# Weight tiles of a streamed decoder layer: from columns of one wide DRAM matrix to one piece of DRAM per tile

## The chip, the cores and the metric

The kernel runs on all 8 cores of one Trainium2 chip, one program on each core, with no exchange between them. A core has TensorE (PE; PEld is its weight load), VectorE (DVE), ScalarE (ACT), GpSimd (POOL), the issuing engine SyncE (SP), and 16 DMA engines. The metric is the device time of the slowest core in microseconds (us); less is better.

## The reference

One decoder layer on 256 positions with 1024 channels, all in float32: conditioning, sparse attention in three branches, and a SwiGLU channel mixer.

```
mod = silu(c) @ ada_w + ada_b                       # six vectors of 1024
h = modulate(rms_norm(x, w_mix), shift_m, scale_m)
x = x + g_m * nsa_mixer(h)                          # compressed, selected and window attention, gated, then w_out
h = modulate(rms_norm(x, w_ffn), shift_f, scale_f)
x = x + g_f * ((silu(h @ w_gate) * (h @ w_up)) @ w_down)   # hidden width 2816
```

## The kernel before

Four groups of two cores share the work: a group owns 64 of the 256 positions, and the two cores of a group own one half of the output channels each. To avoid any exchange, each core computes all that it needs, so each core reads nearly all weights: 69.5 MB of float32.

**The stream.** The host packs all the weights of a core into one DRAM tensor, `stream`, in the order in which the core uses them. The list `PLAN` has 74 tiles: 63 of 128 x 2048 floats (1 MB), one of 128 x 384 (192 KB, the `gates`), and at the end 10 `down_end` tiles of 128 x 512 (256 KB). `stream` is a matrix of 128 rows, one for each SBUF partition, with a pitch of `PITCH` = 134,720 floats, which is 538,880 bytes (526.25 KiB). Tile n is the columns from `STREAM_AT[n]` on. A partition's part of a 1 MB tile is one block of 8,192 bytes, and the blocks of neighbouring partitions lie 526.25 KiB apart.

**The ring.** SBUF holds `NSLOT` = 14 slots of 8 KB per partition. SP walks through `PLAN` (lines 302 to 317). For tile n it waits until the tile that had the slot before, n - 14, is used up (semaphores `used`, `v_used`, `mod_used`), and then issues the transfer at L317 into slot n % 14. For 18 of the last tiles it also waits (L315, `landed_first`) until an earlier tile has landed, so that only about three large tiles are in the queue at a time. All these transfers go through SP's queue and are spread over the 16 DMA engines.

**The order of work.** First DVE turns the `mix` tiles into modulation vectors (L560) while PE multiplies `ck` and `v` tiles (L796). Then come the queries, the compression of keys (L870, L614), and the attention steps (L913, L674, L451, L458, L924), during which DVE also works off the `ffn_mod` and `gm` tiles (L560). Then `w_out`, and the channel mixer in three rounds of gate and up tiles and at last the `down` tiles (all matmuls of 64 rows at L772). The end is a few short DVE operations (L750 to L757) and two stores of the result. The host function `lay_out` fills `stream`, and no device time is spent in it.

Of the kernel before, what the change touches and what calls it, by code (L numbers as in the profile page):

```python
# [24 lines left out]
P = 128  # L25
# [26 lines left out]
NSLOT = 14  # L52
# [13 lines left out]
def head_of(i, hp, t):  # L66

    return (2 * (i // 2) + hp) * HG + 2 * (i % 2) + t
# [30 lines left out]
def landed_first(n):  # L99

    name, j, _ = PLAN[n]
    if name == "down_end":
        return n - (j + 3 if j < 4 else j + 2 if j < 7 else j + 1 if j == 7 else 7 if j == 8 else 6)
    return n - 3 if name in ("gate2", "up2") or name == "down" and j else None


STREAM_AT = [sum(width for _, _, width in PLAN[:n]) for n in range(len(PLAN) + 1)]
PITCH = STREAM_AT[-1] + 64 - STREAM_AT[-1] % 128 + 128
TILE_AT = {(name, n): at for at, (name, n, _) in enumerate(PLAN)}


# [13 lines left out]
def trunk_kernel(nc, dram):  # L125
    with ExitStack() as ctx:
        def sem(name):
            return ctx.enter_context(nc.semaphore(name))
# [17 lines left out]
        def sb(name, shape):  # L146
            return at(name, shape, region(sized(shape)))

        ring = sb("ring", [P, NSLOT, SLOT])
# [87 lines left out]
        slot_in = [sem(f"slot_in{i}") for i in range(NSLOT)]  # L237
# [38 lines left out]
        def done(name):  # L276

            return max(at_n for (n, _), at_n in USED_AT.items() if n == name) + 1
# [20 lines left out]
        @block.sync  # L299
        def _(sp):  # L300
            sp.dma_start(x_nat[:, 0, :], dram["x_nat"][0:P, :]).then_inc(x_in[0], 16)
            for n, (name, j, width) in enumerate(PLAN):
                if n >= NSLOT:

                    before = PLAN[n - NSLOT][0:2]
                    if before[0] == "v":
                        sp.wait_ge(v_used, before[1] + 1)
                    elif before[0] in MODS:
                        sp.wait_ge(mod_used, MOD_AT[before] + 1)
                    else:  # L310
                        sp.wait_ge(used, USED_AT[before] + 1)
                if landed_first(n) is not None:

                    m = landed_first(n)
                    sp.wait_ge(slot_in[m % NSLOT], 16 * (m // NSLOT + 1))  # L315
                at = STREAM_AT[n]
                sp.dma_start(ring[:, n % NSLOT, 0:width], dram["stream"][:, at:at + width]).then_inc(slot_in[n % NSLOT], 16)  # L317
            sp.wait_ge(out_ready, 1)
            sp.dma_start(dram["result"][:, P:2 * P], out_sb[:, P:2 * P]).then_inc(out_done, 16)
            sp.wait_ge(out_done, 32)  # L320
# [756 lines left out]
def lay_out(inputs):  # L1077

    a = {n: np.asarray(w) for n, w in inputs.items()}
    ada, ada_b, w_in, w_out = a["ada_w"][0], a["ada_b"][0], a["nsa_w_in"][0], a["nsa_w_out"][0]  # L1080

    def tiles(w, per):

        k = w.shape[0] // P
        return np.ascontiguousarray(w.reshape(k // per, per, P, -1).transpose(0, 2, 1, 3).reshape(k // per, P, -1))

    def columns(vec):

        return vec.reshape(-1, P).T

    heads = [[head_of(i, hp, t) for i in range(NBLK) for hp in range(2)] for t in range(2)]
    q_cols = np.concatenate([np.arange(h * DK, h * DK + DK) for t in range(2) for h in heads[t]])
    gate_cols = np.array([QD + 6 * KV + br * H + h for t in range(2) for br in range(3) for h in heads[t]])
    out_rows = np.concatenate([np.arange(h * DK, h * DK + DK) for pr in range(NP) for i2 in range(2) for t in range(2)
                               for h in (head_of(2 * pr + i2, hp, t) for hp in range(2))])
    f_rows = np.concatenate([np.arange(FT * t + P * b, FT * t + P * b + P) for b in range(NFB) for t in range(2)])
    kv_cols = {"c": (0, 1), "k": (2, 4), "v": (3, 5)}
    kv_cols = {n: np.concatenate([np.arange(QD + KV * j, QD + KV * j + KV) for j in js]) for n, js in kv_cols.items()}
    cw1 = a["nsa_cmp_w1"][0].reshape(2, 2, STRIDE, DK, P).transpose(0, 1, 3, 2, 4).reshape(2, P, STRIDE * P)
    cmp_pos = a["nsa_cmp_pos"][0].reshape(2, 2, STRIDE, DK).transpose(1, 3, 0, 2).reshape(P, 2 * STRIDE)  # L1100
    cmp_w2 = a["nsa_cmp_w2"][0].transpose(1, 0, 2).reshape(P, 2 * DK)
    qk = np.tile(a["nsa_qk_norm"][0].T, (2, 1))
    slopes = np.array([[2.0 ** (-8.0 * (head_of(m // 2, m % 2, t) + 1) / H) for m in range(STEPS)] for t in range(2)], np.float32)

    shared = {"cw1": np.ascontiguousarray(cw1)}
    by_half = []
    for half in range(HALVES):
        own = [512 * half + 256 * t + np.arange(256) for t in range(2)]
        other = [512 * (1 - half) + 256 * t + np.arange(256) for t in range(2)]
        order = np.concatenate([own[0], other[0], own[1], other[1]])  # L1110
        own = np.concatenate(own)
        w_in_rows = w_in[order]
        m = dict(shared)

        mod_cols = {"mix": (D + order, order), "ffn_mod": (4 * D + order, 3 * D + order)}
        mod_cols = {n: np.stack([w.reshape(KD, P) for w in cols], 1).reshape(-1) for n, cols in mod_cols.items()}
        mod_cols.update(gm=2 * D + order, gf=5 * D + own)
        for name, cols in mod_cols.items():
            m[name] = tiles(ada.T[cols], 2)
        m["ck"] = tiles(w_in_rows[:, np.concatenate([kv_cols["c"], kv_cols["k"]])], 2)  # L1120
        m["v"] = tiles(w_in_rows[:, kv_cols["v"]], 4)
        m["q"] = tiles(w_in_rows[:, q_cols], 2)
        m["gates"] = tiles(w_in_rows[:, gate_cols], KD)
        m["w_out"] = tiles(w_out[out_rows][:, order], 2)
        for name, w in (("gate", a["ffn_w_gate"][0][order]), ("up", a["ffn_w_up"][0][order])):
            for r, n in enumerate(ROUNDS):
                n0 = sum(ROUNDS[:r])
                by_k = tiles(np.concatenate([w[:, FT * t + n0:FT * t + n0 + n] for t in range(2)], 1), KD)[0]
                m[f"{name}{r}"] = by_k.reshape(P, -1, SLOT).transpose(1, 0, 2)
        down = a["ffn_w_down"][0][f_rows][:, own]  # L1130
        m["down"], m["down_end"] = tiles(down[0:4 * NDOWN * P], 4), tiles(down[4 * NDOWN * P:], 1)
        m["x_nat"] = np.ascontiguousarray(a["x"][0][:, order])
        m["table"] = [columns(a["c"][0]), columns(a["norm_mix_w"][0][order]), columns(a["norm_ffn_w"][0][order]),
                      *(columns(ada_b[mod_cols[n]]) for n in ("mix", "ffn_mod", "gm", "gf")), qk, cmp_pos, cmp_w2]
        stream = np.zeros((P, PITCH), np.float32)
        for n, (name, j, width) in enumerate(PLAN):
            stream[:, STREAM_AT[n]:STREAM_AT[n] + width] = m[name][j]
        m = {"stream": stream, **{n: m[n] for n in ("x_nat", "table")}}
        by_half.append(m)

    cores = []
    for core in range(CORES):
        group, half = divmod(core, HALVES)
        m = dict(by_half[half])
        positions = np.tile(np.arange(TQ * group, TQ * group + TQ, dtype=np.float32), 2)[:, None]
        first = np.full((P, 1), TQ * group, np.float32)
        m["small"] = np.ascontiguousarray(np.concatenate([positions, first, np.repeat(slopes, TQ, 0)] + m.pop("table"), 1))
        cores.append(m)
    return cores
# [19 lines left out]
```

## Time and profile before

| | |
|---|---|
| median of 3 runs | 220.14 us (219.85 to 220.37) |
| time of the profiled execution | 220.39 us |
| span of its slowest core (core 4) | 218.7 us |
| spans of all 8 cores | 216.1 to 218.7 us |
| PE busy | 172.3 us, 79% |
| DVE busy | 104.0 us, 48% |
| read from HBM by core 4 | 70.05 MB, 321 GB/s over the span |

The profile shows one execution, and its page is that of the slowest core. A span runs from the first to the last instruction of a core; the profiled time is 1.7 us more than the longest span. The page cuts the span into 40 slices of 5.5 us and gives for each the busy share of the engines in tenths, the busy share of the 16 DMA engines and the rate at which they moved bytes. The chain of work that ended last is followed back from the last instruction: each piece is what released the next one.

### The profile page before, as it was taken

What the parts mean: (1) busy time and instruction counts of PE and PEld (TensorE: products, weight loads), DVE (VectorE), ACT (ScalarE), POOL (GpSimd) and SP (SyncE); (2) the same over time, 40 slices, a digit from 0 to 9 for tenths busy, and PEclk for the clock granted to TensorE, in tenths of its full rate; (3) what the DMA queues carried; (4) which work ended last, traced back from release to release, by engine and by line L of the source; (5) the groups of instructions that cost most, each with busy time, mean ns of one, the idle gap of its engine ahead of it and who ended that gap; (6) DMA issues with size and microseconds to landing.
All of it is one profiled execution on the core that took longest, in us unless ns stands there. A gap on an engine that the chain in (4) does not pass through costs nothing.

```text
span 218.7 us, 2040 instructions; the slowest of 8 cores (216.1 to 218.7 us)
## 1 busy us (share of the span) xinstructions
PE 172.3 (79%) x725; PEld 77.3 (35%) x725; DVE 104.0 (48%) x231; ACT 38.6 (18%) x99; POOL 29.4 (13%) x53
## 2 busy tenths in 40 slices
PE   0339999999999909866576795699997876697794
PEld 0103444444443409734224441233322113132352
DVE  0247939094369896549998993204700001010103
ACT  2220100000006010417597302201001000010000
POOL 7048000005950503000000000100000000000000
PEclk9995699999999985969889997588888888888888
DMA  6999999999999999999999999999999999999991
GB/s 150 271 321 343 345 331 340 330 348 342 322 348 354 324 349 334 309 333 340 334 340 339 351 340 330 348 343 339 349 343 345 340 313 328 331 336 321 300 308 54
DMA packets 11387, 70.33 MB, mean 322 GB/s; under 512 B 1264, under 2 KB 1776, under 8 KB 3312
## 3 DMA queue, kind: packets, MB, share of 16 engines
q1 hardware_dynamic: 10944, 69.47, 94.7%
q10 hardware_dynamic: 432, 0.71, 1.1%
q8 instruction: 6, 0.10, 0.2%
q14 instruction: 5, 0.04, 0.1%
HBM read 70.05 MB, written 0.13 MB: 321 GB/s over the span
## 4 chain that ended last, share of the span: by engine, by line
PE 42%; DMA 27%; DVE 15%; issue 6%; POOL 4%; ACT 4%; POOLq 0%; DVEq 0%; SPq 0%
DMA ring<-stream 27%; PE bank L796 17%; PE bank L772 11%; DVE ring L560 5%; PE bank L870 3%; DVE blocks L614 3%; PE bank L913 2%; POOL root L361 2%; PE bank L807 2%; DVE prob L674 1%; PE bank L790 1%; ACT prob L458 1%; DVE hT L589 1%; ACT prob L451 1%; ACT pt L464 1%
## 5 line engine op out<-in xcount | busy, mean ns | idle before, releaser
L560 DVE CUSTOM_DVE_ANT_0 ring<-ring,c_all,small 128x1024 f32<-128x1024 f32 x44 | 55.1, 1288 | 24.6 <-DMA ring<-stream 24.3
L772 PE MATMUL bank<-ring,h2T 128*64 128x512 f32 (+1 forms) x192 | 50.4, 673 | 8.5 <-DMA ring<-stream 7.9
L796 PE MATMUL bank<-ring,hT 128*128 128x512 f32 x96 | 44.1, 613 | 0.0
L772 PEld LDWEIGHTS bank<-ring,h2T 128*64 128x64 f32 x192 | 14.9, 157 | 40.8 <-issue 22.3
L796 PEld LDWEIGHTS bank<-ring,hT 128*128 128x128 f32 x96 | 18.5, 199 | 20.7 <-issue 20.7
L361 POOL TENSOR_TENSOR root<-var,minus_half 128x2 f32<-128x2 f32 (+4 forms) x5 | 6.4, 1277 | 76.6 <-DVE var L722 42.6
L739 DVE SCALAR_TENSOR_TENSOR sg<-th,bank 128x512 f32<-128x512 f32 (+1 forms) x3 | 1.9, 642 | 23.7 <-ACT th L510 23.7
L772 PE MATMUL bank<-ring,actT 128*64 128x256 f32 x80 | 11.5, 442 | 1.9 <-DVE act_f L744 1.1
L381 POOL TENSOR_SCALAR bias<-dist,small 128x256 f32<-128x256 f32 x8 | 8.3, 1036 | 30.1 <-PE bank L790 30.1
L744 DVE SCALAR_TENSOR_TENSOR act_f<-sg,bank 128x512 f32<-128x512 f32 (+1 forms) x3 | 1.9, 643 | 19.7 <-PE bank L772 19.7
L913 PE MATMUL bank<-kT,qz 128*128 128x512 f32 x16 | 10.6, 773 | 0.9 <-DVE negmax L674 0.9
L391 POOL TENSOR_TENSOR out_sb<-out_sb,mixed 128x128 f32<-128x128 f32 x1 | 0.5, 452 | 78.7 <-DVE mixed L754 78.7
L510 ACT ACTIVATE th<-bank 128x512 f32<-128x512 f32 (+1 forms) x3 | 1.7, 562 | 51.5 <-PE bank L772 51.5
L779 PE MATMUL bank<-c_diag,ones 128*128 128x512 f32 x4 | 3.7, 1070 | 9.0 <-DVE c_diag L541 9.0
L870 PE MATMUL bank<-ring,blocks 128*64 128x128 f32 x64 | 6.6, 403 | 5.0 <-DVE blocks L614 5.0
L451 ACT ACTIVATE prob<-prob,negmax 128x256 f32<-128x256 f32 x16 | 8.0, 499 | 9.1 <-DVE negmax L674 9.1
L415 ACT ACTIVATE kcv<-bank 128x1024 f32<-128x1024 f32 x2 | 1.9, 1024 | 42.6 <-PE bank L796 42.6
L772 PEld LDWEIGHTS bank<-ring,actT 128*64 128x64 f32 x80 | 6.1, 154 | 7.5 <-DMA ring<-stream 2.7
L870 PEld LDWEIGHTS bank<-ring,blocks 128*64 128x64 f32 x64 | 6.4, 220 | 5.9 <-DVE blocks L614 5.9
L924 PE MATMUL bank<-ident,prob 128*128 128x128 f32 x32 | 5.4, 295 | 3.6 <-ACT pt L464 3.5
L614 DVE TENSOR_TENSOR blocks<-bank,small 64x512 f32<-64x512 f32 (+1 forms) x8 | 7.8, 976 | 0.2
L772 PE MATMUL bank<-ring,oT 128*64 128x512 f32 x32 | 7.7, 625 | 0.0
(170 smaller groups left out, 162.8 us busy)
## 6 DMA issues: line engine op xcount, KB each, us to landing
ring<-stream SPq DMA_DIRECT2D x63, 1024.0 KB, 25.5
ring<-stream SPq DMA_DIRECT2D x10, 256.0 KB, 7.6
x_nat<-x_nat SPq DMA_DIRECT2D x1, 512.0 KB, 4.9
x_nat<-x_nat ACTq DMA_DIRECT2D x1, 512.0 KB, 11.4
ring<-stream SPq DMA_DIRECT2D x1, 192.0 KB, 23.8
small<-small ACTq DMA_DIRECT2D x1, 121.0 KB, 6.0
result<-out_sb ACTq DMA_DIRECT2D x1, 64.0 KB, 1.6
result<-out_sb SPq DMA_DIRECT2D x1, 64.0 KB, 1.7
```

What stands on the lines that cost most here:

```text
L361: g.tensor_tensor(root[0:parts, w], var[0:parts, w], minus_half[0:parts, 0:w.stop - w.start], ALU.pow).then_inc(root_ready, 1)
L381: g.tensor_scalar(bias[:, m, :], dist[:], slope, None, ALU.mult)
L451: s.activation(prob[:, m % 4, br, :], prob[:, m % 4, br, :], ACT.Exp, bias=negmax[:, m, br:br + 1], scale=-1.0, accum_out=den[:, m, br:br ...
L560: ins = v.tensor_tensor_reduce(part, part, c_all[:], 1.0, small[:, bias_at + a:bias_at + a + 1], ALU.mult, ALU.add, out[:, a:a + 1])
L614: last = v.tensor_tensor(dst, src, spread(spread(pos, 1, count), 1, G), ALU.add)
L772: ins = t.matmul(out[TQ * ct:TQ * ct + TQ, 0:n], lhs, rhs[:, ct * n:(ct + 1) * n], start=first, stop=last)
L779: t.matmul(bank[half][:, :], ones[:], c_diag[:, 4 * half:4 * half + 4, :].rearrange("p k n -> p (k n)"), start=True, stop=True).then_inc(c ...
L796: last = t.matmul(bank[banks[tt]][:, :], hT[:, k, tt * P:(tt + 1) * P], w, start=(k == 0), stop=(k == KD - 1))
L807: t.matmul(bank[2][TQ * ct:TQ * ct + TQ, :], select[:, tt, TQ * ct:TQ * ct + TQ], x_nat[:, tt, TILE * ct:TILE * ct + TILE], start=(tt == 0 ...
L870: ins = t.matmul(bank[5][TQ * kv:TQ * kv + TQ, 0:P], blocks[:, kv, l, :], w1[kv][:, l * P:(l + 1) * P], start=(l == 0), stop=(l == STRIDE ...
L913: t.matmul(bank[S_BANK[m % 2]][:, :], qz[:, hp, i, :], kT[:, i // 2].rearrange("p b n -> p (b n)"), start=True, stop=True).then_inc(s_read ...
L924: last = t.transpose(bank[PT_BANK[m % 2]][:, to:to + P], prob[:, m % 4, br, kt * P:(kt + 1) * P], ident[:])
```

## The change

`stream` becomes flat: tile n is one piece of 128 x width floats in a row, and there is no pitch any more. Inside a tile the 128 blocks stand in another order: with `QUAD` = 4, the block of partition 4a + b stands at place 32b + a. So the partitions 0, 1, 2, 3 find their blocks at places 0, 32, 64 and 96, a quarter of the tile apart (256 KB for a large tile), and the partitions 0, 4, 8, ... find theirs side by side. The transfer reads the tile through a view with dimensions a (32), b (4) and w (the width), whose first two together are the 128 partitions in their order. The destination, the size of each block, the order of the tiles, the waits and all work on the other engines stay as they are.

```diff
-PITCH = STREAM_AT[-1] + 64 - STREAM_AT[-1] % 128 + 128
+QUAD = 4
...
-                at = STREAM_AT[n]
-                sp.dma_start(ring[:, n % NSLOT, 0:width], dram["stream"][:, at:at + width]).then_inc(slot_in[n % NSLOT], 16)
+                at = P * STREAM_AT[n]
+                rows = dram["stream"][0, at:at + P * width].rearrange("(b a w) -> a b w", b=QUAD, w=width)
+                sp.dma_start(ring[:, n % NSLOT, 0:width], rows).then_inc(slot_in[n % NSLOT], 16)
...
-        stream = np.zeros((P, PITCH), np.float32)
+        stream = np.empty((1, P * STREAM_AT[-1]), np.float32)
         for n, (name, j, width) in enumerate(PLAN):
-            stream[:, STREAM_AT[n]:STREAM_AT[n] + width] = m[name][j]
+            by_place = m[name][j].reshape(P // QUAD, QUAD, width).transpose(1, 0, 2)
+            stream[0, P * STREAM_AT[n]:P * (STREAM_AT[n] + width)] = by_place.reshape(-1)
```

## Rows read from the trace of the kernel before

**Rows 1.** Span of each core in us and its mean granted TensorE clock.

```profile
core 0: 218.2 us, clock 0.843
core 1: 216.1 us, clock 0.838
...
core 4: 218.7 us, clock 0.860
core 5: 217.7 us, clock 0.854
```

**Rows 2.** The page's slices on core 4: DMA busy tenths and rate.

```profile
DMA  6999999999999999999999999999999999999991
GB/s 150 271 321 343 345 331 340 330 348 342 322 348 354 324 349 334 309 333 340 334 340 339 351 340 330 348 343 339 349 343 345 340 313 328 331 336 321 300 308 54
```

**Rows 3.** The page's queue of the stream, and issues with us to landing.

```profile
q1 hardware_dynamic: 10944, 69.47, 94.7%
...
ring<-stream SPq DMA_DIRECT2D x63, 1024.0 KB, 25.5
ring<-stream SPq DMA_DIRECT2D x10, 256.0 KB, 7.6
```

**Rows 4.** Chain that ended last, 139 us on: start us, us, what.

```profile
139.55 9.61 PE bank L772 x32
...
149.18 29.25 DMA ring<-stream
...
178.49 9.61 DMA ring<-stream
...
188.16 9.17 DMA ring<-stream
...
197.41 10.20 DMA ring<-stream
...
207.65 6.83 PE bank L772 x48
...
214.57 0.43 DVE mixed L750
```

**Rows 5.** Windows of core 4: busy us of each engine, PEclk, DMA share, GB/s.

```profile
20.00:60.00 40.00, 40.00 (x101) 18.28 (x98) 23.32 (x44) 0.66 (x2) 9.66 (x15) 0.92 0.99 337
60.00:100.00 40.00, 32.48 (x183) 19.79 (x182) 28.82 (x64) 9.78 (x25) 8.28 (x9) 0.87 0.99 336
100.00:150.00 50.00, 37.21 (x166) 16.29 (x165) 33.45 (x91) 20.96 (x60) 0.55 (x1) 0.85 0.99 340
150.00:175.00 25.00, 22.66 (x86) 6.77 (x82) 7.26 (x12) 1.47 (x3) 0.00 (x0) 0.81 1.00 344
175.00:200.00 25.00, 18.99 (x88) 6.66 (x88) 1.24 (x2) 1.09 (x2) 0.00 (x0) 0.81 1.00 329
```

**Rows 6.** Tile ring on SP, windows 30:60, 60:80, 160:200: issue ns min/median/max, us to landing.

```profile
L317 SPq DMA_DIRECT2D ring<-stream x8: 327/465/687, 33.2 to 54.7; - x8
DMA to landing us min/median/max: 16.7/23.9/29.4
...
L317 SPq DMA_DIRECT2D ring<-stream x10: 327/541/5672, 67.2 to 74.7; - x10
DMA to landing us min/median/max: 14.6/26.5/35.1
...
L317 SPq DMA_DIRECT2D ring<-stream x8: 327/328/331, 175.4 to 197.4; - x8
DMA to landing us min/median/max: 9.2/9.5/10.2
```

**Rows 7.** What SP waited for: us in total, times, longest.

```profile
SPq L315 <- DMA ring<-stream: 51.2, 13, 23.7
SPq L317 <- PE bank L796: 38.7, 4, 12.1
SPq L317 <- PE bank L772: 21.6, 12, 6.3
```

**Rows 8.** Idle time of PE's weight load at L772 by releaser, all core 4.

```profile
PEld bank L772 <- DMA ring<-stream: 20.5, 17, 2.1
```

## The prediction

> **What bounds the kernel now.** I read four views, in this order. First the slices: from the third slice on the 16 DMA engines are busy nine tenths or more until the last slice [rows 2]. The reader is to see that this holds through every stage, whatever PE and DVE do, and that the rate under the same full busy share still moves between 309 and 354 GB/s. Engines that are always busy and yet deliver 14% more in one slice than in another are not short of issued work: the time of a block itself changes. Second the queue: the 10,944 packets of the stream's queue take 94.7% of 16 engines' span [rows 3], so nearly all of the kernel's time is this one stream. Third the chain that ended last: from 149.18 us to 207.6 us it is four pieces of DMA (29.25, 9.61, 9.17 and 10.20 us) with PE only behind them [rows 4]. PE's weight loads wait for landings 17 times, 20.5 us in all [rows 8]. Fourth SP: it waits for slots and for earlier landings for long stretches [rows 7], which looks like a brake, but the transfers that it does issue land 14.6 us later at the least between 30 and 80 us, and 9.2 us at the least between 160 and 200 us [rows 6]. There was always work queued in front of them. So the kernel is bound by the rate of the weight stream in all stages, and compute only sets the first microseconds and the last.
>
> The size of that bound: the five windows from 20 to 200 us give (40 x 337 + 40 x 336 + 50 x 340 + 25 x 344 + 25 x 329) / 180 = 337.5 GB/s [rows 5]. One large tile of 1.0486 MB takes 3.11 us, and 63 of them [rows 3] take 195.7 us. With 16 engines at a share of 0.99 a block of 8,192 bytes takes 16 x 0.99 x 8192 / 337.5 = 384 ns.
>
> **The change, part by part.**
>
> *Bytes, blocks and their number.* Nothing changes: the same 128 blocks of 8,192 bytes for each large tile, the same destinations. 0 us.
>
> *The issue on SP.* The view of the source has one dimension more. The trace has no such transfer. An issue takes 327 to 541 ns at the median of the windows [rows 6]. If the new form took twice that, it would be some 0.5 us for a tile whose turn comes every 3.11 us, and the queue ahead covers it: 14.6 - 3.1 = 11.5 us at the thinnest place of the middle, 9.2 - 3.1 = 6.1 us at the end. Below nothing it can't be worth more than that either, since nobody waits for it. 0 us. Without this cover (a queue that runs dry) it would cost 74 x 0.5 = 37 us; that needs issues ten times as long as now, and I leave it out.
>
> *The addresses.* This is the whole change. Before, the blocks read at one time lie multiples of 526.25 KiB apart and spread over all 69 MB; after, all of them lie within one or two 1 MB pieces. No row prices this. The bounds are the fastest and the slowest full slice between 11 and 200 us under the old layout, 354 and 309 GB/s [rows 2]: if the memory served the new order always as it served the old one at its best, 195.7 us would become 195.7 x 337.5 / 354 = 186.6 us, a gain of 9.1 us; at its worst 195.7 x 337.5 / 309 = 213.8 us, a loss of 18.1 us. Nearer than single slices are stretches of 25 us: 344 and 329 GB/s [rows 5], which give a gain of 195.7 x (1 - 337.5/344) = 3.7 us and a loss of 195.7 x (337.5/329 - 1) = 5.1 us. I take the gain of 3.7 us. Why a gain: the rate under full busy share varies from slice to slice [rows 2] though the engines, the block sizes and the load of the other cores are the same, so something between engines and memory collides more at some times than at others, and blocks that lie side by side and are read at the same time give fewer different places to collide in. Why only so much: at 337.5 GB/s the stream already runs at 95% of its best slice.
>
> The Trainium skill bears on the ceiling (HBM Reference, Specifications): two cores share a memory domain, and about 358 GB/s of it falls to each. The stream's 337.5 GB/s is 94% of that [rows 5]. As an estimate from this page, the most that any layout could give would be 195.7 x (1 - 337.5/358) = 11.2 us, where the slices alone say 9.1 us.
>
> *Who receives the gain.* It counts only if the DMA engines stay fed and if the end follows the last landing. Fed: the thinnest queue before 175 us is the transfer issued in the window from 60 us on, with 11.5 us of other tiles ahead of it. By then the most that can have been saved is 4.7% of 65 us, 3 us. In the last stage SP keeps three tiles queued by its own wait for landings (9.2 to 10.2 us from issue to landing [rows 6] is three tiles of 3.11 us), and these waits move earlier with the landings. The early stage, where PE is busy without a break (40.00 of 40 us [rows 5]), doesn't hold the stream back either: it delays slots, and that is the waiting of 38.7 us for L796 [rows 7] which the queue covers. So the full 3.7 us arrive at 207.6 us. The end: after the last large tile PE works 6.83 us on 48 matmul records and then DVE finishes [rows 4]. The ten small tiles land beside this; a faster stream there gives nothing since PE is on the path itself, and a slower one costs at most a few tenths. The first two slices, in which the stream has not reached its rate yet (150 and 271 GB/s [rows 2]), I leave unchanged.
>
> *The sum.* 218.7 - 3.7 = 215.0 us of span; with the 1.7 us around it 216.7 us for the profiled execution, which was 220.39 us and so 0.25 us above the median. Against the median: 220.14 - 3.7 = 216.4 us.
>
> **Rivals.**
>
> *A: the layout doesn't matter (same).* The changes of rate from slice to slice would come from a load shared between cores, not from where the blocks lie; all cores end within 1.2% of each other [rows 1], as they would if a fixed total were shared out. For it speaks that 95% of the best slice is already reached. Against it, only that the rate varies under constant load. Then 220.1 us. Since the half of the gain's reach that rows show (3.7 us) is eight times what a measurement can tell, a result of nothing needs the two orders to agree to 0.2% of the rate, and I give it a fifth of the chances.
>
> The Trainium skill has a rule for this (DMA: Bandwidth & Descriptors, Latency and other measured facts): row pitches at large powers of two halve the rate, and a pitch padded by a few KiB or tiles laid out contiguously give it back. The pitch here, 526.25 KiB, is 14.25 KiB off 512 KiB, so by this rule the old layout is as free of the effect as the new one; the trace agrees so far as the windows hold 329 to 344 GB/s without a collapse in any [rows 5]. By this rule the time would stay at 220.1 us, rival A's.
>
> *B: slower, by blocks that start alike.* The old pitch of 2,105 times 256 bytes makes the blocks that are read at the same time start at different remainders of any large power of two. The new blocks all start at multiples of 8,192 bytes of the tile, and sixteen engines that start a tile together ask for addresses with equal low bits at one time. If that makes them queue for the same part of memory, every block lengthens. The price from the slower stretch is 5.1 us, so 225.2 us; at the slowest slice 18.1 us, so 238.2 us. It decides once a block takes more than 384 ns on average; each 1% on it (4 ns) costs 2.0 us. For it: the even spread was a property of the old pitch only. Against it: engines that collide once are shifted against each other afterwards, and a shift lasts.
>
> *C: slower, by another sharing-out of blocks to engines.* The source's first dimension falls from 128 to 32. If the transfer is thereby cut differently, an engine may write other partitions than now, or fewer engines may take part. If it were 8 engines, the stream would take up to twice as long; 32 divides by 16, so I count on all of them. A cut that makes two engines meet at the same partitions would cost at least the slow slice: 238 us or more. No row shows such a transfer.
>
> *D: the full gain.* The rate stays at that of the best slice, 354 GB/s: 220.14 - 9.1 = 211.0 us. This is the upper half of my own case.
>
> **How the numbers follow.** Faster by the better order, from just below the present time to the full gain (my case with D): 0.50, with 216.4 us as the likeliest and 211.0 to 219.6 us as its own range. A: 0.20. B: 0.22. C: 0.08. The range of 8 in 10 goes from 211.5 to 225.2 us: it leaves out C, the part of B above the slower stretch (0.06), and the very top of D (0.03). A measurement of this kernel tells about 0.2%, 0.44 us, from no change; so faster 0.50, same 0.20, slower 0.30.
>
> **What the profile after would show.** Right: the windows from 20 to 200 us at 344 GB/s with the DMA share still 0.99 or 1.00 (a block of 377 ns); landings of the large tiles every 3.05 us; the chain from 149 us on still DMA, its last large landing at about 203.9 us; the end of 6.83 us of PE unchanged; times from issue to landing in the thinnest window a little under 14.6 us but far over 3.1 us. A shows itself in 337 GB/s and the same chain. B in a lower rate at full busy share, with the same number of packets. C in another number of packets for a tile or in a DMA share well below 0.99 while tiles are queued. If issues at L317 grew to several us, the step on SP was wrong; if the DMA share fell while SP waits for slots, the step on who receives the gain was.

## The result: half a microsecond, and where the rest of the rate went

The changed kernel takes 219.64 us at the median of 22 runs, the kernel before 220.15 us beside it: a ratio of 0.9978 with a 95% interval of 0.9969 to 0.9988. (One of the 22 runs fell in a slower state of the chip, and the ratios here and below leave such runs out.) The direction was forecast, the size was not: 0.5 us where 3.7 us were expected. The profiled execution took 219.13 us with a longest span of 217.3 us (core 0).

The page's slices after, to be laid beside [rows 2], and the queue of the stream:

```profile
DMA  5999999999999999999999999999999999999991
GB/s 138 301 311 339 348 335 360 326 344 351 353 356 329 328 340 330 356 324 323 333 342 338 354 339 351 335 345 350 350 345 342 330 342 290 288 357 335 336 297 51
...
q1 hardware_dynamic: 10944, 69.47, 94.7%
```

The share and the number of packets are as in [rows 3]. The rates moved: more slices at 350 and over (10, where core 4 of before had two), but also two at 290 and 288 (179 to 190 us), lower than any in the middle of [rows 2]. The windows show it without the accident of one slice. First the kernel before, then the one after (window, its length, busy us of PE, PEld, DVE, ACT and POOL, PEclk, DMA share, GB/s). Shown are core 0, whose last stretch got slower, and core 5, whose last stretch did not:

```profile
core 0: us, PE busy (x) PEld busy (x) DVE busy (x) ACT busy (x) POOL busy (x), PEclk, DMA share, GB/s
20.00:175.00 155.00, 137.82 (x512) 62.13 (x509) 92.62 (x210) 31.51 (x87) 17.84 (x25) 0.79 0.99 338
175.00:200.00 25.00, 21.35 (x108) 7.90 (x107) 1.93 (x3) 2.47 (x5) 0.00 (x0) 0.90 0.99 330
...
core 5: us, PE busy (x) PEld busy (x) DVE busy (x) ACT busy (x) POOL busy (x), PEclk, DMA share, GB/s
20.00:175.00 155.00, 132.33 (x532) 61.31 (x532) 92.28 (x209) 32.88 (x89) 17.49 (x23) 0.87 1.00 339
175.00:200.00 25.00, 18.69 (x86) 6.88 (x84) 1.24 (x2) 1.09 (x2) 0.00 (x0) 0.77 0.99 323
```

```profile
core 0: us, PE busy (x) PEld busy (x) DVE busy (x) ACT busy (x) POOL busy (x), PEclk, DMA share, GB/s
20.00:175.00 155.00, 128.75 (x519) 58.31 (x519) 92.73 (x209) 32.21 (x87) 17.99 (x20) 0.88 1.00 342
175.00:200.00 25.00, 18.56 (x90) 6.54 (x88) 1.24 (x2) 1.09 (x2) 0.00 (x0) 0.81 0.99 321
...
core 5: us, PE busy (x) PEld busy (x) DVE busy (x) ACT busy (x) POOL busy (x), PEclk, DMA share, GB/s
20.00:175.00 155.00, 131.55 (x519) 59.99 (x520) 92.84 (x209) 32.44 (x87) 16.83 (x20) 0.85 0.99 341
175.00:200.00 25.00, 18.30 (x90) 6.67 (x88) 1.24 (x2) 1.09 (x2) 0.00 (x0) 0.81 1.00 326
```

Over all eight cores the stretch from 20 to 175 us went from 338.6 to 341.6 GB/s (+0.9%), and the stretch from 175 to 200 us from 331.6 to 325.8 GB/s (-1.7%; six cores lost 3 to 18 GB/s, two gained 1 and 3). Both at a DMA share of 0.99 or 1.00, so it is the time of a block that changed. What is left from 20 to 200 us is 337.8 to 339.4 GB/s, 0.5%.

The other views, transfers of the tile ring on SP (windows 60:80 and 160:200), and the chain from 138 us on:

```profile
L318 SPq DMA_DIRECT2D ring<-stream x11: 535/712/5130, 62.9 to 79.6; - x11
DMA to landing us min/median/max: 18.2/30.0/35.5
...
L318 SPq DMA_DIRECT2D ring<-stream x8: 534/534/535, 174.6 to 197.5; - x8
DMA to landing us min/median/max: 8.4/9.0/10.9
```

```profile
138.68 7.38 PE bank L773 x28
...
146.08 31.98 DMA ring<-stream
...
178.12 8.38 DMA ring<-stream
...
186.57 10.86 DMA ring<-stream
...
197.48 5.04 PE bank L773 x24
...
203.82 9.30 PE bank L773 x64
...
213.22 0.44 DVE mixed L751
```

An issue costs 534 ns at the least where it cost 327 [rows 6], and nobody waits for it: between 60 and 80 us a transfer still lands 18.2 us after its issue at the least, between 160 and 200 us 8.4 us. On this core the chain is DMA until 197.43 us and names PE from there on.

**The end is the stream too.** The chain puts the end down to PE in both kernels (6.83 us before [rows 4], 9.30 us after). The weight loads of PE tell more exactly what it worked against; first the kernel before (core 4), then the one after (core 0):

```profile
213.70 0.22 PEld L772 LDWEIGHTS bank<-ring,actT 128*64 128x64 f32 x4 [0.49 <-DMA ring<-stream]
214.34 1.07 PEld L1067 LDWEIGHTS bank<-ring,actT 128*64 128x64 f32 x16 [0.43 <-DMA ring<-stream]
...
212.34 0.21 PEld L773 LDWEIGHTS bank<-ring,actT 128*64 128x64 f32 x4 [0.48 <-DMA ring<-stream]
212.99 1.06 PEld L1068 LDWEIGHTS bank<-ring,actT 128*64 128x64 f32 x16 [0.43 <-DMA ring<-stream]
```

The loads wait for one small tile after the other. The last of them has landed at 214.89 us (before, core 4) and 213.53 us (after, core 0). On each of the eight cores and in both kernels the last matmul ends 0.7 to 0.8 us behind this landing, and the span ends 3.7 to 3.8 us behind it. So the stream bounds the kernel to its last tile, and not only to the last large one.

**What the windows don't show: the engines part.** A tile has landed when the last of the 16 DMA engines has delivered its blocks, and the semaphore of each slot records 16 landings, one of each engine. From these records, averaged over the eight cores of the profiled execution, I take the time between the first and the last of a tile's 16 landings (spread, mean of the tiles 40 to 54), and for the last large tile (63) the mean of its 16 landings and the last of them:

```
kernel (us)      spread, tiles 40 to 54   spread, tile 63   tile 63 mean   tile 63 last
before                   2.96                  2.55            204.77         206.32
after                    3.59                  2.15            203.64         204.90
```

Around tile 54 the mean engine was 1.30 us earlier than before (174.70 for 176.00), but the last one only 0.72 us (176.97 for 177.69). The slots are given back, and PE is served, by the last one. At tile 63 this loss is gone: the last engine is 1.42 us earlier than before, the mean one 1.13 us. These two executions are 1.26 us apart as they stand, the medians 0.5 us; so the profile after is one of the better executions, and its rates flatter the change. The spread is that of one execution, too: the same kernel profiled once more (below) had 4.48 us.

### The profile page after: what moved, and what is told of

It is laid out like the page before. It is cut to its first block, busy times and chain, and to the rows that moved or that the text cites. A ratio compares the mean times of both kernels' runs of the same rounds, so it can differ in the third digit from the quotient of the medians.

```text
span 217.3 us, 2040 instructions; the slowest of 8 cores (214.9 to 217.3 us)
## 1 busy us (share of the span) xinstructions
PE 170.5 (78%) x725; PEld 75.4 (35%) x725; DVE 104.0 (48%) x231; ACT 38.7 (18%) x99; POOL 30.2 (14%) x53
## 4 chain that ended last, share of the span: by engine, by line
DMA 40%; PE 40%; DVE 13%; ACT 3%; issue 1%; SPq 1%; POOL 1%; DVEq 0%
DMA ring<-stream 40%; PE bank L797 17%; PE bank L773 14%; DVE ring L561 6%; PE bank L914 3%; DVE prob L675 2%; PE bank L937 2%; SPq L318 1%; ACT prob L459 1%; ACT pt L465 1%; DVE kT L641 1%; PE bank L791 1%; PE bank L946 1%; PE bank L962 1%; POOL root L362 1%
## 5 line engine op out<-in xcount | busy, mean ns | idle before, releaser
L797 PE MATMUL bank<-ring,hT 128*128 128x512 f32 x96 | 42.4, 592 | 0.0
L797 PEld LDWEIGHTS bank<-ring,hT 128*128 128x128 f32 x96 | 17.7, 190 | 19.6 <-issue 19.6
L871 PE MATMUL bank<-ring,blocks 128*64 128x128 f32 x64 | 5.3, 342 | 4.6 <-DVE blocks L615 4.6
L773 PE MATMUL bank<-ring,hT 128*64 128x512 f32 x32 | 7.7, 605 | 0.2 <-DMA ring<-stream 0.2
```

The source lines that it names most:

```text
L773: ins = t.matmul(out[TQ * ct:TQ * ct + TQ, 0:n], lhs, rhs[:, ct * n:(ct + 1) * n], start=first, stop=last)
L797: last = t.matmul(bank[banks[tt]][:, :], hT[:, k, tt * P:(tt + 1) * P], w, start=(k == 0), stop=(k == KD - 1))
L871: ins = t.matmul(bank[5][TQ * kv:TQ * kv + TQ, 0:P], blocks[:, kv, l, :], w1[kv][:, l * P:(l + 1) * P], start=(l == 0), stop=(l == STRIDE ...
```

## The experiments

The experiments ran in four sessions, and ratios are against the kernel before in the same session. It took 220.25 us (chip 3), 220.13 us (chip 5), 223.15 us (chip 3 again) and 219.60 us (chip 0). One chip is thus 1.3% apart from itself between two sessions, so times and rates of different sessions are compared with care.

### What limits the stream: the stream alone

All work but the transfers was taken out, so these kernels only move the 74 tiles and store zeros. The waits for used slots go too:

```diff
             for n, (name, j, width) in enumerate(PLAN):
-                if n >= NSLOT:
-                    ...
-                if landed_first(n) is not None:
-                    ...
+                m = n - 8
+                if m >= 0:
                     sp.wait_ge(slot_in[m % NSLOT], 16 * (m // NSLOT + 1))
```

They ran in both layouts on 8 cores, then on 4 (`core_ids` 0, 2, 4, 6), then on one.

> All computing is left out: the kernel only moves the 74 tiles in the old layout, at most 8 in flight, and stores zeros. 68.9 MB at the 338 GB/s of the whole kernel are 204 us, so 207 to 211 us in all. Theory S (the rate is what two cores that share a memory have together, the layout moves it by 1% at most): the rate stays 335 to 342 GB/s. Theory W (the compute engines' traffic or the waits of the ring hold the stream back): 350 GB/s or more, under 203 us.

Measured: 214.12 us, ratio 0.972 (0.9706 to 0.9735). A miss in time: my 207 to 211 us forgot the start (the first tile has landed after 6.9 us), the 2.3 us behind the last landing and the 1.7 us around the span; the rate is what was asked about, 338.6 GB/s from 20 to 200 us over all cores. That agrees with theory S. Without any compute the kernel is 6 us shorter only, and its rate is that of the whole kernel (337.8).

> The same in the new layout. Theory S: within 2 us of the same kernel in the old layout. Theory G (the new order is faster by 1.5 to 2%, and the whole kernel gives it back in its last stages, where few tiles are in flight): 3 to 4 us less than the old layout here, 344 GB/s.

Measured: 213.84 us, 0.28 us less, ratio 0.9712 (0.9693 to 0.973). The rate from 20 to 200 us is 341.6 GB/s, 0.9% more. Theory S by the time, and neither by the rest: a gain in rate of 0.9% should be worth 1.8 us. Two places show where it went. The rate rose up to 175 us (343.0 for 338.6 GB/s) and fell behind it (333.6 for 338.5), as in the whole kernel. The landings of tile 63 show the other: mean engine 199.97 before, 198.40 after (-1.57 us); last engine 201.22 and 200.94 (-0.28 us). The spread is 2.44 us in the old layout and 4.04 us in the new one. Over all runs the mean core's span is 0.83 us shorter, that of the slowest core 0.18 us. So the loss needs no compute engine, no ring with three tiles queued and no lower TensorE clock in the last stage (core 0 of the whole kernel had 0.81 there, and 0.90 before): the new layout brings most engines and most cores forward and a few hardly at all.

> The stream alone in the old layout, on the cores 0, 2, 4 and 6 only, so that no neighbour reads. Theory S: the rate leaps to 400 GB/s or more and the time falls under 178 us. If the old layout itself cost something (rival: far blocks are slow), the rate stays under 360 GB/s.

Measured: 214.11 us, no leap. The profile lists the cores of the execution as 0, 1, 2 and 3:

```profile
core 0: 212.1 us, clock 1.000
core 1: 211.1 us, clock 1.000
core 2: 211.7 us, clock 1.000
core 3: 212.2 us, clock 1.000
```

Every second entry of the list was asked for. By these numbers four cores side by side ran, so the experiment didn't take the neighbours away. It shows that half the chip is no faster than the whole one: what is shared is shared by four cores at most.

> The stream alone in the new layout on the cores 0, 2, 4 and 6. Theory S: the same as the old layout there within 1%, 400 GB/s or more, because then the DMA engines themselves are the bound. If the two layouts differ here by more than 1%, the layout acts on a single core too.

Measured: 213.43 us, 340.8 GB/s, spread 4.60 us against 2.50 us of the old layout on the same four cores. The same picture as on eight.

> The stream alone, old layout, as one program on one core, so that no other core reads at all (the run on four cores used the cores 0 to 3, two of them still side by side). Theory S (two cores share a rate of about 678 GB/s): 400 GB/s or more and 165 to 178 us. If the rate stays at 338 GB/s and the time at 212 us, the core's own path is the bound and not the sharing.

> The same in the new layout. Theory S: the same time as the old layout alone on one core within 1 us; the layout acts only where two cores collide. If the layout acts on a single core, 1% or more less than the old one.

Measured: 174.90 us in the old layout, 175.17 us in the new one. The slices of the old one, and its window and that of the new one:

```profile
GB/s 185 430 428 426 422 424 420 422 424 420 418 422 422 422 416 420 424 420 424 424 420 420 424 420 424 422 424 422 420 418 424 422 422 422 424 418 408 388 185 215
...
20.00:160.00 140.00, 0.00 (x0) 0.00 (x0) 1.00 1.01 421
```

```profile
20.00:160.00 140.00, 0.00 (x0) 0.00 (x0) 1.00 1.01 421
```

The reader is to see how even this is: 416 to 430 GB/s until the small tiles come, where core 0 of the changed kernel had 288 to 360. Alone, a core's 16 engines are the bound (by the records of the packets a block of 8,192 bytes takes 315 ns on average, against 387 ns for the same stream on eight cores), the spread of the engines is 0.5 us in either layout, and the layout changes the time by 0.3 us. That the whole kernel is bound by a rate that cores share is shown: the same stream gets 421 GB/s with one core and 339 with four or eight. The layout changed the rate only where cores share; a core alone is bound by its engines, so it can't tell more of the layout than that. The Trainium skill (HBM Reference, Specifications) says that two cores share a domain of 716 GB/s; two neighbours here reach 677 GB/s in the old layout and 683 in the new one, 5% under it.

That neighbours share can be read from the traces of these runs. I cut the time from 25 to 175 us of each core into steps of 2 us and correlated the rates of every two cores (1 means that they rise and fall together, 0 that they have nothing to do with each other):

```
stream alone         neighbours (0-1, 2-3, ...)   all other pairs   variation of a core's rate
old, 8 cores                   0.55                    0.08               13.1 GB/s
old, cores 0 to 3              0.49                    0.04               12.5 GB/s
new, 8 cores                   0.10                    0.15               22.7 GB/s
new, cores 0 to 3              0.31                    0.13               23.9 GB/s
```

(Means over the pairs; the variation is the standard deviation of the steps.) In the old layout neighbours slow down together and other cores don't, in the whole kernel too (0.57 and 0.13). This fits a share between two, and it bears out that the four cores were two pairs of neighbours. A core alone varies by 1.6 to 1.8 GB/s. In the new layout the variation is nearly twice as large and is no longer common to the neighbours on eight cores: what makes it is open.

### Which part of the change does it

> Whole kernel, the old matrix with its pitch of 526.25 KiB, but rows permuted and the transfer issued through the same kind of three-dimensional view as in the change. It has the longer issue on SP (535 ns for 327) without neighbouring blocks. If the form of the transfer costs or gives anything by itself, this differs from 220.15 us; I expect 220.0 to 220.4 us. If the form is what spreads the engines apart, their spread in landing a tile grows here from 2.9 to 4 us at 170 us.

```diff
-                sp.dma_start(ring[...], dram["stream"][:, at:at + width])
+                rows = dram["stream"][:, at:at + width].rearrange("(b a) w -> a b w", b=4)
+                sp.dma_start(ring[...], rows)
```

The host puts the rows of the matrix in the order that this view undoes.

Measured: 220.00 us, ratio 0.9997 (0.9983 to 1.0011), spread 2.91 us, issues of 534 ns at the least. The form of the transfer and the longer issue cost nothing, and the order of the rows over the wide matrix gives nothing.

> Whole kernel, tiles as one piece each, but the 128 blocks in the order of the partitions, so that an engine's next block is the next 8 KB and the engines read 32 KB or more apart. Theory N (what matters is that all engines read neighbours at one time): no gain, 220.0 to 221 us, or a loss. Theory P (one piece per tile is what matters, in whatever order): as the changed kernel, 219.6 us.

```diff
-.rearrange("(b a w) -> a b w", b=QUAD, w=width)
+.rearrange("(p w) -> p w", w=width)
```

The host writes the blocks in the same order.

Measured: 219.24 us, ratio 0.9961 (0.9944 to 0.9978), spread 3.55 us, 340.5 GB/s from 20 to 175 us. Theory P, and if anything better than the change, which had 0.9978 in another session: the one piece per tile is what raises the rate and the spread. The order that puts the blocks of the partitions 0, 4, 8, ... side by side isn't needed.

> Whole kernel, the new order, but with 256 bytes of padding behind each block of 8,192, so that blocks no longer start at multiples of 8 KB. Theory E (some engines are slower all through because an engine always reads at the same place relative to large powers of two): the spread of the engines shrinks from 4 to about 2.9 us and the time falls to 218 to 219 us. If the starts don't matter: 219.6 us.

```diff
-STREAM_AT = [sum(width for _, _, width in PLAN[:n]) for n in range(len(PLAN) + 1)]
+STREAM_AT = [sum(width + 64 for _, _, width in PLAN[:n]) for n in range(len(PLAN) + 1)]
...
-.rearrange("(b a w) -> a b w", b=QUAD, w=width)
+.rearrange("(b a w) -> a b w", b=QUAD, w=width + 64)[:, :, 0:width]
```

Measured: 220.07 us, ratio 0.9990 (0.9967 to 1.0014), spread 4.78 us. Theory E in this form is wrong: staggered starts don't bring the engines together. Whether the 0.2% is gone the interval leaves open, and 4.78 us is little more than the 4.48 us of a second execution of the changed kernel.

> Whole kernel, the new order, with a gap of 40 KB between tiles (80 floats for each of 128 rows), so that an engine reads at another place relative to 256 KB in each tile. Theory E: the slow places change hands from tile to tile, the spread falls under 3 us and the mean rate stays, so 218 to 218.8 us. If the slow engines are slow for another reason: 219.6 us with a spread of 4 us.

```diff
-STREAM_AT = [sum(width for _, _, width in PLAN[:n]) for n in range(len(PLAN) + 1)]
+STREAM_AT = [sum(width + 80 for _, _, width in PLAN[:n]) for n in range(len(PLAN) + 1)]
```

Measured: 219.45 us, ratio 0.9964 (0.9948 to 0.9979), spread 3.57 us. The time is 0.65 us above theory E's range and near the 219.6 us of the other reading, and the spread contradicts E.

> Even tiles in the plain order, odd tiles in the quarter order, one piece each. Theory E (an engine is slow because of the place it reads): the places change from tile to tile, so the spread of the engines around 160 us falls from 3.6 us under 3 and the time to 218.5 us. Theory F (the drift belongs to the engines and to one-piece tiles as such): spread 3.4 to 4 us and 0.996 to 0.998.

```diff
-rows = rows.rearrange("(b a w) -> a b w", b=QUAD, w=width)
+rows = rows.rearrange("(b a w) -> a b w", b=QUAD, w=width) if n % 2 else rows.rearrange("(p w) -> p w", w=width)
```

Measured: 219.31 us, ratio 0.9996 (0.9973 to 1.0019), spread 3.89 us. The spread is that of theory F: changing the places from tile to tile doesn't bring the engines together. The ratio is not (0.996 to 0.998 were expected), though the interval reaches that far.

> The changed kernel once more, as the measure for the others of this call: 0.9978 of the kernel before, within 0.0015.

No edit against the changed kernel. Measured: 219.65 us, ratio 1.0018 (0.9994 to 1.0042), spread 4.48 us. A miss: here the changed kernel gains nothing that can be told, and the two intervals don't meet, so even the 0.2% doesn't hold in every session.

> One piece per tile, blocks in the order of the partitions, and a gap of 40 KB between tiles. Theory P (only the one piece per tile counts): 0.996 to 0.998, as the changed kernel. Theory Q (the plain order is better than the quarter order, since its issue is shorter and its blocks make an engine read 32 KB on end): 0.9965 or less and at least 0.3 us under the changed kernel of the same call.

The edits of the plain order and of the gap together. Measured: 218.79 us, ratio 0.9946 (0.9929 to 0.9964), spread 3.76 us. This is the best version of all, 0.81 us under the kernel before and 0.86 us under the changed kernel of the same session, which is theory Q's mark. What its two parts, the plain order and the gap, give each was not taken apart side by side; on chip 5 the plain order without a gap (0.9961) and the quarter order with one (0.9964) were equal.

The spans of all runs of a session show that the slowest core gains less than the others. Means over the runs, in us; "before" is the kernel before in the same session:

```
kernel        mean core - before   slowest core - before   slowest - mean core (before)
after_again        -0.35                +0.49                  1.70 (0.86)
alternate          -0.57                -0.02                  1.41 (0.86)
flat_gap           -1.26                -0.94                  1.18 (0.86)
flat_plain         -0.87                -0.85                  1.05 (1.03)
tile_gap           -0.98                -0.81                  1.20 (1.03)
quad_pad           -0.69                -0.25                  1.47 (1.03)
far_quad           -0.04                -0.19                  0.88 (1.03)
```

Every one-piece layout makes the average core 0.3 to 1.3 us faster. But the metric is the slowest of eight. In the quarter order without a gap, in its padded form and in the alternating one, the slowest core falls back 1.4 to 1.7 us behind the mean, where the kernel before has about 1 us; in 21 runs of the changed kernel beside the result it was 1.46 us, and with the stream alone 1.57 us (0.92 in the old layout). Which core is the slowest changes from run to run. That this has the same cause as the spread of the engines is likely and not shown.

### The last stage

> The changed kernel with six large tiles in the queue instead of three for gate2, up2 and down. Theory T (the last stage gives the gain back because the few queued tiles tie the fast engines to the slowest): the rate from 175 to 200 us rises from 326 to 338 GB/s or more and the time falls to 218.3 to 219 us. If the spread of the engines counts only at the very end: 219.6 us, with a spread of 4 us at the last tiles in place of 2.

> The kernel before with the same deeper queue. Theory T: less to win, since its engines are 3 us apart and not 4: 219.7 to 220.2 us. If it gains as much as the changed one, the depth has nothing to do with the layout.

```diff
-    return n - 3 if name in ("gate2", "up2") or name == "down" and j else None
+    return n - 6 if name in ("gate2", "up2") or name == "down" and j else None
```

Measured: 223.46 us, ratio 1.0006 (0.9981 to 1.0032), for the changed kernel, and 223.00 us, ratio 0.9997 (0.9976 to 1.0019), for the one before. The window from 175 to 200 us on the slowest core of the changed kernel with six queued, and then the landings of both:

```profile
175.00:200.00 25.00, 16.12 (x88) 5.92 (x90) 1.24 (x2) 1.09 (x2) 0.00 (x0) 1.00 1.00 334
```

```
kernel (us)           spread   tile 63 mean   tile 63 last
before, six queued     3.03       207.14         208.65
after, six queued      4.41       205.97         208.55
```

Half of theory T is right: with six tiles queued the rate doesn't fall in the last stage. Over all cores it is 335.5 GB/s up to 175 us and 337.0 behind it, and in the old layout 333.9 and 334.0; with three queued, in the first session, it fell from 341.6 to 325.8 and from 338.6 to 331.6. The other half is wrong: nothing is won by it. The mean engine is 1.17 us earlier than in the old layout, the last one 0.10 us, and the last small tile lands at the same time in both (216.37 and 216.36 us). The spread at tile 63 is 4.57 us with six queued (3.16 in the old layout) and was 2.15 (2.55) with three. That is what the other reading of the run had expected. So with three tiles queued the rate falls and the engines end close together, and with six the rate holds and the last engine is late.

That the fall is the price of keeping the engines together is a reading and not shown. Against it: the stream alone has eight tiles queued, and in the new layout its rate falls too (343.0 to 333.6 GB/s). Nor does every one-piece layout show the fall: from 175 to 200 us the plain order has 332.1 GB/s and with a gap 329.4, as the old matrix (331.6, and 327.9 with its rows permuted), while the forms with the quarter order have 321.5 to 328.1.

### What equal starts cost

> The kernel before with a row pitch of 1 MiB (262,144 floats) in place of 526.25 KiB, so all blocks read at one time start alike. Rival B of the prediction (equal starts collide): the rate falls and the time rises by 5 us at least; by the Trainium skill (DMA: Bandwidth & Descriptors) a pitch at a large power of two can halve the rate, which would give 400 us. If starts don't matter at all: 220 us.

```diff
-PITCH = STREAM_AT[-1] + 64 - STREAM_AT[-1] % 128 + 128
+PITCH = 1 << 18
```

Measured: 320.01 us, ratio 1.4559 (1.4531 to 1.4587). Its slices:

```profile
DMA  5799999999999999999999999999999999999993
GB/s 147 246 242 242 238 235 248 252 250 213 248 240 221 183 148 215 227 246 244 272 240 242 241 140 228 252 250 232 126 233 251 228 197 137 247 244 244 213 249 78
```

The DMA share is 0.91 to 0.99 on the eight cores and the rate 232 GB/s from 20 to 175 us over all of them; a block of 8,192 bytes takes 557 ns where it took 387. Equal starts at a distance of 1 MiB do collide. The Trainium skill (DMA: Bandwidth & Descriptors, Latency and other measured facts) has, for copies between two tensors in HBM, 207 GB/s at a row pitch of 512 KiB, 164 at 2 MiB, 103 at 4 and 8 MiB, and 214 once 4 KiB are added to the 4 MiB. This run agrees in kind; the halving that I expected belongs to the larger pitches, and the rate here fell by 31%. Equal starts inside one 1 MB tile don't collide in this way: the change has them and is not slower. Rival B's mechanism exists, but it hangs on the distance of the blocks, not on their starts alone.

## Why the prediction was wrong, point by point

- **What bounds the kernel: right.** The stream at full DMA share in all stages. The one-core runs add what it is: not the engines, which can do 421 GB/s, but the rate shared between cores.
- **The issue on SP at 0 us: right.** 327 ns became 534 ns, and the kernel with the long issue in the old layout shows a ratio of 0.9997.
- **The addresses, a gain of 3.7 us: wrong, this is the step that failed.** I took the rate of the best stretch of 25 us (344 GB/s) as what a better order could hold throughout. The order gave 341.6 GB/s up to 175 us where there were 338.6. As 195.7 x (1 - 338.6/341.6) that is 1.7 us, less than half. The variation from slice to slice, from which I inferred room for a layout, is there in the new layout too and stronger (288 to 360 GB/s on core 0). It is gone with one core alone. So it comes from sharing, as rival A said, and its best stretch was no measure of what an order can do. The reason I gave, blocks that lie side by side and are read at the same time, isn't it either: the plain order gains as much.
- **The rate holds to the end: wrong.** The sum had the better rate for all 63 tiles. In the last stage it fell, and 337.8 to 339.4 GB/s from 20 to 200 us is worth 195.7 x (1 - 337.8/339.4) = 0.9 us.
- **Who receives the gain: wrong.** "So the full 3.7 us arrive at 207.6 us" counted with a mean rate. A tile waits for the last of 16 engines, and the metric for the slowest of eight cores. With the stream alone, 1.57 us of the mean engine become 0.28 us of the last one at tile 63, and 0.83 us of the mean core 0.18 us of the slowest. In the whole kernel the loss between engines is not seen at tile 63 (the mean engine gains 1.13 us, the last one 1.42, in a good execution). The loss between cores is: 1.46 us from the mean core to the slowest, where the kernel before has about 1 us. Of the 0.9 us the medians keep 0.5 us, and in a later session none.
- **Queue depths: right.** The stream never ran dry.
- **The end of 6.83 us on PE: wrong, at little cost.** The small tiles don't land beside it: PE's weight loads wait for one after the other, and the span ends 3.7 to 3.8 us behind the last landing. The last large tile came at 205.97 us on the slowest core, not at 203.9.
- **Rival A (no change, 220.1 us)** came closest to the time: 219.64 us is 0.5 us from it and 3.2 us from my forecast, and in the second session of the same kernel it holds. Its reason, the shared rate, is shown; its "not from where the blocks lie" holds for the orders inside a tile only, as the layout moves the rate by 0.9% and a pitch of 1 MiB by 31%. **B and C** did not happen; **D** was out of reach.
- **The full bound.** For two neighbours the rate from 20 to 200 us stays between 674 and 685 GB/s in all layouts but the pitch of 1 MiB (666 to 672 with six tiles queued, in the slowest session). The estimate of 11.2 us from the Trainium skill (HBM Reference, Specifications) needed its 358 GB/s for a core; the best layout had 341.6, which is 95% of that.

What stays open: which engines fall behind and why one-piece tiles part them. The records have 16 landings for a tile without the engines' names. The gap and the alternating order speak against the place an engine reads in a tile (3.57 and 3.89 us, where the change had 3.59 and 4.48). Why one-piece tiles raise the rate at all is open too.

## What to carry to other kernels

A rate that varies at full DMA share is no proof of room for a better layout: first run the stream on one core alone, and if it is even there, the variation comes with the sharing. Judge a layout by the last of a tile's landings and by the slowest core, not by the mean rate in the windows. When the chain names PE at the end, look whether its weight loads still wait for landings. A pitch of 1 MiB is to be avoided; a pitch of 526.25 KiB and a tile in one piece came within 0.6% of each other. If a tile is put in one piece, the plain order is enough: the quarter order was no faster, and without a gap its slowest core fell further behind.

## What the runs showed of the hardware

- One core alone moved 421 GB/s, with the 16 engines within 0.5 us of each other; four or eight cores moved 334 to 342 GB/s each, with 2.4 to 4.8 us between the first and last engine of a tile.
- In the old layout the rates of two neighbouring cores rose and fell together (correlation 0.55 in steps of 2 us, 0.08 for other pairs); in the changed layout they did not (0.10 and 0.15), and a core's rate varied more (22.7 GB/s for 13.1).
- A row pitch of 1 MiB for blocks of 8,192 bytes cost 100 us of 220, 232 GB/s for 338.6.
- A source with one dimension more takes 534 ns to issue for 327 ns.
- Tiles in one piece raised the mean rate by 0.6 to 1.0% up to 175 us in every order tried (340.5 to 342.0 GB/s for 338.6), and put the engines further apart in every one (3.55 to 4.78 us for 2.96).
